# Attention values per head ahead of the probabilities, in a hybrid decoder layer on one core

## The chip, the core and the metric

The kernel runs on one core of a Trainium2 chip. It is timed in device microseconds for one execution; the time is the median over several runs. One further execution was recorded by the hardware profiler, and all rows below are from it. TensorE is called PE here (PEld its weight loads), VectorE DVE, ScalarE ACT, GpSimd POOL, and SyncE, which issues most transfers, SP.

## The reference

One decoder layer for 1024 tokens of width 1024, in float32. An input projection feeds two mixers: a retention with 8 heads of 64, and a sparse attention with 8 heads of 64 over a shared latent of 128 numbers for each token. An indexer scores all keys of each token and picks its 256 best; the attention is a softmax over these alone. Both mixers go through one output projection, a residual with its norm, a gated feed-forward part, and a gated embedding. What the change touches is the attention's values:

```python
probs = jax.nn.softmax(logits, axis=-1)               # 128 queries x keys, for each head
o_lat = jnp.einsum('bthk,btkc->bthc', probs, kv_sel)  # latent outputs: 128 numbers for each head
...
y_dsa = jnp.einsum('bshc,hcd->bshd', o_lat, w_uv[i])  # 64 numbers for each head
mix = jnp.concatenate([y_ret, y_dsa], axis=-1) @ w_out[i]
```

Since both products are linear, the latents can just as well be multiplied by `w_uv` first and the probabilities applied to the result.

## The kernel before

All data stay on the chip's SBUF where they can; the program is written out for each engine by hand, and semaphores order the engines. It has three parts: projection, indexer and retention (to some 470 us), the attention loop, and the feed-forward part, a dense stream of PE products to the end.

**The loop.** It has 64 steps, t = 8b + h, for 8 blocks b of 128 queries and 8 heads h, and some steps more for what lags behind (`TAIL`). Block b sees b + 1 key blocks of 128. In a step, PE makes the logits of step t (two passes, high and low part of the keys), transposes the probabilities of step t − 2 (`prob_transposes`), and multiplies those of step t − 3 by the latents (`prob_values`, line 917): one float32 product for each key block, which the PE runs as two passes. DVE masks the logits and takes the row maximum (`mask_logits`, L2034); ACT makes the exponents with their row sums (`exponent`) and copies the transposed probabilities out of PSUM (`read_probs`, L1433), into one of two buffers PT.

After each half block of four heads the latent outputs are copied by ACT (`read_latent`, L1439), and `head_values` (L927) multiplies them by `w_uv`, whose tile WUV is padded with zeros so that two heads land in one 128-column output. DVE scales the result by the reciprocal row sums (`read_head_values`, L2041 and L2045) into YD. After the second half PE transposes YD (`y_transposes`, L934), ACT copies it into YDT, and the output projection (`out_projection`, L982, 16 passes of 512 columns) follows 7 steps behind the block's last head. ACT, POOL and SP then add the stored retention half, normalize the row block and add it to the residual rows XR (two buffers, loaded by SP), and PE transposes the normalized rows for the feed-forward part (`ffn_transposes`, L992).

**What stands beside it.** DVE runs rounds of the top-k selection (L1891 to L1894, with two drains of the engine in each) for later blocks behind its masks, a fixed number in each block:

```python
BESIDE = {0: 2, 1: 4, 2: 5, 3: 6, 4: 8, 5: 9, 6: 9}
```

In block 0, PE makes some transposes of the identity that nobody reads (`keep_clock(7, 12 if t == 2 else 3)`, L716). In block 7 ACT and DVE split the first feed-forward rows and weights into high and low parts (`first_gate_lo`, L2088).

**Order.** Each engine does its instructions in the order written: a loop over t calls each function at a fixed lag, `at_block(t, lag)` for once a block and `at_half(t, lag)` for once a half block. `YDT` and PSUM banks 6 and 7 are single: who writes them next waits on the semaphore of the last reader.

## Time and profile before

| what | value |
|---|---|
| time, median of 3 runs | 1487.19 us (1485.62 to 1487.53) |
| span of the profiled execution | 1482.2 us; the runs are 3.4 to 5.3 us above it |
| PE busy | 1425.8 us (96%) |
| PEld busy | 1170.3 us (79%) |
| DVE busy | 1073.9 us (72%) |
| ACT busy | 630.9 us (43%) |
| POOL busy | 329.8 us (22%) |
| instructions | 19698 |

The span runs from the first to the last instruction of the profiled execution; the profile gives no other time for that execution. A busy share is an average over all stages: which engine sets the pace in a stage is read from that stage. PE products are pipelined, so one instruction lasts longer than the distance to the next one; what a pass costs in a dense stretch is the distance of starts.

### The profile page before, as it was taken

The page shows a single profiled execution, that of the slowest core. Times are in us where ns is not written, and L with a number is a line of the kernel's source. Part 1 is how long each engine was busy: PE and PEld are TensorE (multiplying, and loading weights), DVE is VectorE, ACT ScalarE, POOL GpSimd, SP SyncE. Part 2 cuts the span into 40 slices and gives each one's busy share as a digit, 9 for nine tenths or more (in the row PEclk, how much of TensorE's full clock was granted, in tenths as well). Part 3 has the DMA queues.
Part 4 walks back from the last instruction along what each step waited for, and adds up shares of the span by engine and source line. Part 5 has one row for each costly group of instructions (what it writes and reads, how often), then busy time and mean ns, then how long its engine had stood idle before and what let it go on. Part 6 is the DMA issues. An engine that isn't in the chain of part 4 may idle for free.

```text
span 1482.2 us, 19698 instructions
## 1 busy us (share of the span) xinstructions
PE 1425.8 (96%) x7119; PEld 1170.3 (79%) x7119; DVE 1073.9 (72%) x1552; ACT 630.9 (43%) x1237; POOL 329.8 (22%) x392
## 2 busy tenths in 40 slices
PE   7999999999899899999999999999999999999998
PEld 7887888887676667887678888888887888888886
DVE  5749988999897768984496777777777665556543
ACT  5444543317625656666342222222222555443211
POOL 3544557603611445544000000000000000000000
PEclk9999999999999999999999999999999999999999
DMA  6322223227133011113314555555546977662111
GB/s 207 79 54 81 80 82 111 85 79 249 51 128 121 30 57 54 61 44 91 81 57 142 170 170 171 170 170 171 170 160 219 333 240 233 222 226 101 58 57 43
DMA packets 138256, 189.30 MB, mean 128 GB/s; under 512 B 13872, under 2 KB 76720, under 8 KB 138160
## 3 DMA queue, kind: packets, MB, share of 16 engines
q1 hardware_dynamic: 121328, 152.44, 32.1%
q10 hardware_dynamic: 16832, 35.61, 6.3%
q8 instruction: 57, 0.93, 0.3%
q14 instruction: 39, 0.32, 0.1%
HBM read 130.34 MB, written 57.67 MB: 127 GB/s over the span
## 4 chain that ended last, share of the span: by engine, by line
PE 76%; DVE 7%; issue 5%; ACT 4%; DVEq 3%; POOL 3%; DMA 1%; SPq 0%; ACTq 0%; POOLq 0%
PE ps L708 20%; PE ps L709 20%; PE ps L710 20%; PE ps L982 4%; PE ps L917 3%; DVE sc L1878 2%; DVEq L1894 2%; PE ps L908 2%; DVEq L1892 1%; PE ps L880 1%; PE ps L927 1%; DMA raw<-in_w_in 1%; PE ps L836 1%; PE ps L900 1%; PE ps L834 1%
## 5 line engine op out<-in xcount | busy, mean ns | idle before, releaser
L2464 POOL TENSOR_TENSOR smf<-smf,sml 128x1 f32<-128x1 f32 x16 | 9.1, 581 | 742.4 <-DVE smf L2345 628.3
L1891 DVE MAX8 m<-sc 128x8 f32<-128x640 f32 (+5 forms) x176 | 162.1, 921 | 10.1 <-issue 2.0
L1893 DVE MATCH_REPLACE8 sc<-m,sc 128x640 f32<-128x640 f32 (+5 forms) x176 | 159.6, 907 | 1.1 <-issue 0.9
L708 PE MATMUL ps<-bh,ah 128*128 128x512 f32 x308 | 120.7, 392 | 2.8 <-DVE u2b L2202 2.8
L710 PE MATMUL ps<-bh,al 128*128 128x512 f32 x308 | 120.3, 391 | 0.0
L709 PE MATMUL ps<-bl,ah 128*128 128x512 f32 x308 | 120.3, 391 | 0.0
L708 PE MATMUL ps<-wbh,xth 128*128 128x512 f32 (+1 forms) x320 | 119.2, 372 | 0.0
L709 PE MATMUL ps<-wbl,xth 128*128 128x512 f32 (+1 forms) x320 | 118.2, 369 | 0.0
L710 PE MATMUL ps<-wbh,xtl 128*128 128x512 f32 (+1 forms) x320 | 118.1, 369 | 0.0
L2292 DVE TENSOR_TENSOR al<-ra,ah 128x512 fp32r<-128x512 f32 x77 | 53.2, 691 | 72.8 <-ACT ah L1634 72.4
L708 PE MATMUL ps<-th,ssh 128*128 128x512 f32 x240 | 93.6, 390 | 1.9 <-DVE u2b L2178 1.2
L709 PE MATMUL ps<-tl,ssh 128*128 128x512 f32 x240 | 93.4, 389 | 0.0
L710 PE MATMUL ps<-th,ssl 128*128 128x512 f32 x240 | 93.4, 389 | 0.0
L2470 POOL TENSOR_TENSOR wbl<-raw,wbh 128x512 fp32r<-128x512 f32 (+1 forms) x56 | 70.5, 1264 | 91.1 <-ACT wbh L1252 91.0
L1634 ACT CAST ah<-ra 128x512 fp32r<-128x512 f32 x77 | 47.8, 620 | 100.2 <-DMA rb<-down_sums 51.2
L917 PE MATMUL ps<-pt,ckv 128*128 128x128 f32 x576 | 75.1, 276 | 0.4
L1511 ACT CAST ssh<-ss 128x2048 fp32r<-128x2048 f32 x20 | 38.3, 1914 | 79.3 <-DVE ss L2154 79.3
L917 PEld LDWEIGHTS ps<-pt,ckv 128*128 128x128 f32 x576 | 69.8, 192 | 1.3 <-issue 0.9
L708 PEld LDWEIGHTS ps<-bh,ah 128*128 128x128 f32 x308 | 58.2, 189 | 15.3 <-DVE u2b L2202 3.2
L710 PEld LDWEIGHTS ps<-wbh,xtl 128*128 128x128 f32 x320 | 61.2, 191 | 10.4
L709 PEld LDWEIGHTS ps<-wbl,xth 128*128 128x128 f32 x320 | 61.2, 191 | 9.0
L708 PEld LDWEIGHTS ps<-wbh,xth 128*128 128x128 f32 x320 | 61.3, 192 | 8.9
(320 smaller groups left out, 3762.1 us busy)
## 6 DMA issues: line engine op xcount, KB each, us to landing
raw<-in_w_in SPq DMA_DIRECT2D x49, 256.0 KB, 3.0
wt<-in_w_ffn_down SPq DMA_DIRECT2D x44, 256.0 KB, 7.2
down_sums<-wt ACTq DMA_DIRECT2D x44, 256.0 KB, 5.0
ra<-hidden_sums SPq DMA_DIRECT2D x44, 256.0 KB, 2.9
...
```

What stands on the lines that cost most here:

```text
L708: pe.matmul(o, ah, wh, start=start, stop=False, skip_group_check=resumes)
L709: pe.matmul(o, ah, wl, start=False, stop=False, skip_group_check=resumes)
L710: return pe.matmul(o, al, wh, start=False, stop=stop, skip_group_check=resumes)
L908: m = pe.transpose(pair(2)[:, j * P:(j + 1) * P], LM[t % 3][:, j * P:(j + 1) * P], ID)
L917: m = pe.matmul(bank(6)[:, (h % 4) * P:(h % 4 + 1) * P], CKV[:, j, :], PT[t % 2][:, j * P:(j + 1) * P], start=(j == 0), stop=(j == b))
L982: m = pe.matmul(pair(2)[:, ds], YDT[:, k, :], WO[:, k, ds], start=(k == 0), stop=(k == NP - 1))
L1511: sc.copy(SSH[slot][:, :, :, :], SS[slot][:, :, :, :]).then_inc(s["a_gh"], 1)
L1634: sc.copy(AH[i][:, :], RWA[i][:, :]).then_inc(s["a_dhh"], 1)
L1891: v.max(M8[:, :], sc_b)
L1893: v.match_replace(sc_b, M8[:, :], sc_b, PICKED)
L2292: v.tensor_tensor(lo[i][:, :], raw[i][:, :], hi[i][:, :].bitcast(F32), ALU.subtract)\
L2470: g_.tensor_tensor(WBL[c % 2][:, k, 0:w], RAW[raw_slot(n)][:, 0:w], WBH[c % 2][:, k, 0:w].bitcast(F32), ALU.subtract).then_inc(s["p_wlo"], 1)
```

## The change

The 128 latents of each key block are multiplied by `w_uv` of all heads once, in steps 2 to 7 of the loop (`block_values`: 128 tokens times 8 heads of 64, 512 columns, in PSUM bank 6 or 7), in place of the identity transposes; ACT copies each result into a tile VT (`read_values`). WUV and its zero padding on POOL go; WUVR comes by one load.

`prob_values` then works for a pair of heads at every second step. Each head's values, 64 columns of VT, are the stationary operand, the probabilities (PT, now three buffers) the moving one; the first head's output stands in partitions 0 to 63 and the second's in 64 to 127, and their passes alternate. The output has the transposed form that the output projection wants, so `head_values`, `read_latent`, `y_transposes` and `read_y` go.

As the queries are now along the columns, the reciprocal row sums must be transposed too: `sum_roots` on DVE spreads each head's reciprocals over 64 columns, into YDT; `sum_transposes` transposes two such tiles for a half block, behind the products in the same bank; `read_sums` on ACT copies the result back into YDT; `scale_values` on DVE multiplies the products by it, into YDT again. `sum_roots` waits for the output projection of the block before, the last reader of YDT.

The output projection follows 5 steps behind the block's last head, not 7, and what comes after it moves with it. XR has one buffer, whose load SP issues when the rows of the block before are normalized and stored. `first_gate_lo` moves three steps later, `sum_row(1, 0)` waits for it; CKVT moves, and the unread output of the square, JB, becomes uint8.

```diff
-    CKVT = sb("ckvt", [P, S], 164)
+    CKVT = sb("ckvt", [P, 2, S], 24)
...
-    WUV = sb("wuv", [P, H, P], 68)
+    WUVR = sb("wuvr", [P, H, HD], 126)
+    VT = [sb(f"vt{j}", [P, H * HD], a) for j, a in enumerate((128, 130, 132, 8, 10, 68, 70, 204.5))]
...
-    XR = [sb(f"xr{i}", [P, D], 44 + 4 * i) for i in range(2)]
+    XR = sb("xr", [P, D], 44)
...
-    PT = [sb(f"pt{i}", [P, S], 120 + 4 * i) for i in range(2)]
-    OTS = [sb(f"ots{i}", [P, 512], 128 + 2 * i) for i in range(2)]
-    YD = sb("yd", [P, 512], 132)
+    PT = [sb(f"pt{i}", [P, S], a) for i, a in enumerate((120, 124, 48))]
...
-    ADD_LAG, SQ_LAG, FN_LAG, FT_LAG = 9, 10, 11, 12
+    NPAIRS = STEPS // 2
+    OUT_LAG = 5
+    ADD_LAG, SQ_LAG, FN_LAG, FT_LAG = (OUT_LAG + i for i in (2, 3, 4, 5))
...
+    VALUES_AT = {2: (0, 1), 3: (2, 3), 4: (4,), 5: (5,), 6: (6,), 7: (7,)}
+
+    def value_bank(j):
+        return bank(6 if j in (1, 3) else 7)
+
+    def pairs_done(t):
+
+        return t // 2 + 1
...
+            if b >= 1:
+                sp.wait_ge(s["st_x1"], 16 * b)
+                sp.wait_ge(s["a_fss"], b)
+                sp.wait_ge(s["fn_made"], b)
+                sp.dma_start(XR[:, :], x_t[:, b, :]).then_inc(load_xr, 16)
             if b + 1 < RT:
                 sp.wait_ge(s["a_mss"], b + 1)
                 sp.wait_ge(s["p_gm"], b + 1)
                 load_mix(b + 1)
             sp.wait_ge(s["x1_made"], b + 1)
-            sp.dma_start(x1_dram[b * P:(b + 1) * P, :], XR[b % 2][:, :]).then_inc(s["st_x1"], 16)
-            if b + 2 < RT:
-                sp.wait_ge(s["st_x1"], 16 * (b + 1))
-                sp.wait_ge(s["a_fss"], b + 1)
-                sp.wait_ge(s["fn_made"], b + 1)
-                sp.dma_start(XR[b % 2][:, :], x_t[:, b + 2, :]).then_inc(load_xr[b % 2], 16)
...
+        def block_values(j):
+
+            if j == 0:
+                pe.wait_ge(s["load_wuk"], 16 * 3)
+            if j >= 2:
+                pe.wait_ge(s["a_vt"], j - 1 if j < 5 else j)
+            c = j % 4 * P
+            pe.matmul(value_bank(j), CKVT[:, j // 4, c:c + P], WUVR[:, :, :].rearrange("p h d -> p (h d)"),
+                      start=True, stop=True).then_inc(s["t_vt"], 1)
...
-            if 2 <= t < H:
-                keep_clock(7, 12 if t == 2 else 3)
+            for j in VALUES_AT.get(t, ()):
+                block_values(j)
...
-        def prob_values(t):
-            b, h = divmod(t, H)
-            pe.wait_ge(s["a_tp"], tp_at[("tr", t)] + 1)
-            if t % 4 == 0 and t >= 4:
-                pe.wait_ge(s["a_ots"], t // 4)
+        def prob_values(m):
+
+            b, i = divmod(m, NP)
+            pe.wait_ge(s["a_tp"], tp_at[("tr", 2 * m + 1)] + 1)
+            g = m // 2
+            if m == 0:
+                pe.wait_ge(s["a_vt"], 4)
+            if m == 2:
+                pe.wait_ge(s["a_vt"], RT)
+            if m % 2 == 0 and g >= 2:
+                pe.wait_ge(s["v_ms"], g - 1)
             for j in range(b + 1):
-                m = pe.matmul(bank(6)[:, (h % 4) * P:(h % 4 + 1) * P], CKV[:, j, :], PT[t % 2][:, j * P:(j + 1) * P],
-                              start=(j == 0), stop=(j == b))
-            m.then_inc(s["t_pv"], 1)
-
-        def head_values(g):
-            pe.wait_ge(s["a_ots"], g + 1)
-            if g == 0:
-                pe.wait_ge(s["load_wuk"], 16 * (2 + H))
-            ms_free(("y", g))
-            for hh in range(4):
-                m = pe.matmul(bank(7)[:, hh // 2 * P:(hh // 2 + 1) * P], OTS[g % 2][:, hh * P:(hh + 1) * P],
-                              WUV[:, 4 * (g % 2) + hh, :], start=(hh % 2 == 0), stop=(hh % 2 == 1))
-            m.then_inc(s["t_ms"], 1)
-
-        def y_transposes(b):
-            ms_free(("yt", b))
-            for k in range(NP):
-                m = pe.transpose(bank(7)[:, k * P:(k + 1) * P], YD[:, k * P:(k + 1) * P], ID)
-            m.then_inc(s["t_ms"], 1)
+                for half, t in enumerate((2 * m, 2 * m + 1)):
+                    ins = pe.matmul(bank(6 + g % 2)[HALF[half], m % 2 * P:(m % 2 + 1) * P], VT[j][:, t % H * HD:(t % H + 1) * HD],
+                                    PT[t % 3][:, j * P:(j + 1) * P], start=(j == 0), stop=(j == b))
+            ins.then_inc(s["t_pv"], 1)
+
+        def sum_transposes(g):
+
+            pe.wait_ge(s["v_rs"], g + 1)
+            for i in range(2):
+                pe.transpose(bank(6 + g % 2)[:, (2 + i) * P:(3 + i) * P], YDT[:, 2 * (g % 2) + i, :], ID)
...
                 tp_free(("m0", b))
-                pe.wait_ge(s["a_ms"], ms_read(ms_at[("yt", b)])[0] + 1)
+                pe.wait_ge(s["v_ms"], 2 * (b + 1))
...
-            if t < STEPS and at_block(t - 1, 7) is None and at_block(t - 2, 7) is None:
+            if t < STEPS and at_block(t - 1, OUT_LAG) is None and at_block(t - 2, OUT_LAG) is None:
                 logits(t)
-            if t + 1 < STEPS and at_block(t - 1, 7) is not None:
+            if t + 1 < STEPS and at_block(t - 1, OUT_LAG) is not None:
                 logits(t + 1)
-            values_first = at_late(t - 1, FT_LAG) is not None
-            if values_first and 3 <= t <= STEPS + 2:
-                prob_values(t - 3)
             if 2 <= t <= STEPS + 1:
                 prob_transposes(t - 2)
-            if not values_first and 3 <= t <= STEPS + 2:
-                prob_values(t - 3)
-            if at_half(t, 4) is not None:
-                head_values(at_half(t, 4))
-            if at_block(t, 6) is not None:
-                y_transposes(at_block(t, 6))
-            if at_block(t, 7) is not None:
+            if at_half(t, 3) is not None:
+                sum_transposes(at_half(t, 3))
+            if t % 2 == 0 and 4 <= t <= STEPS + 2:
+                prob_values((t - 4) // 2)
+            if at_block(t, OUT_LAG) is not None:
                 if t + 1 < STEPS:
                     logits(t + 1)
-                out_projection(at_block(t, 7), 0)
-                out_projection(at_block(t, 7), 1)
-            if t == STEPS + 7:
+                out_projection(at_block(t, OUT_LAG), 0)
+                out_projection(at_block(t, OUT_LAG), 1)
+            if t == STEPS + OUT_LAG:
...
-            if t >= 2:
-                act.wait_ge(s["t_pv"], t - 1)
-            sc.copy(PT[t % 2][:, 0:keys], pair(2, keys)).then_inc(s["a_tp"], 1)
...
-        def read_latent(g):
-            act.wait_ge(s["t_pv"], 4 * (g + 1))
-            if g >= 2:
-                act.wait_ge(s["t_ms"], ms_at[("y", g - 2)] + 1)
-            sc.copy(OTS[g % 2][:, :], bank(6)).then_inc(s["a_ots"], 1)
-
-        def read_y(b):
-            act.wait_ge(s["t_ms"], ms_at[("yt", b)] + 1)
-            if b >= 1:
-                act.wait_ge(s["t_tp"], tp_at[("mx", b - 1)] + 1)
-            sc.copy(YDT[:, :, :], bank(7).rearrange("p (k c) -> p k c", k=NP)).then_inc(s["a_ms"], 1)
+            if t >= 3:
+                act.wait_ge(s["t_pv"], pairs_done(t - 3))
+            sc.copy(PT[t % 3][:, 0:keys], pair(2, keys)).then_inc(s["a_tp"], 1)
+
+        def read_values(j):
+            act.wait_ge(s["t_vt"], j + 1)
+            sc.copy(VT[j][:, :], value_bank(j)).then_inc(s["a_vt"], 1)
+
+        def read_sums(g):
+
+            b, half = divmod(g, 2)
+            act.wait_ge(s["t_pv"], 2 * (g + 1))
+            sc.copy(YDT[:, 2 * half:2 * half + 2, :], bank(6 + half)[:, 2 * P:4 * P].rearrange("p (k c) -> p k c", k=2)).then_inc(s["a_rs"], 1)
...
-            if at_block(t, 6) is not None:
-                read_y(at_block(t, 6))
+            for j in VALUES_AT.get(t, ()):
+                read_values(j)
             if at_half(t, 3) is not None:
-                read_latent(at_half(t, 3))
+                read_sums(at_half(t, 3))
...
-        def read_head_values(g):
+        def sum_roots(g):
             b, half = divmod(g, 2)
             c = (b % 2) * H + 4 * half
             dve.wait_ge(s["a_ex"], 4 * (g + 1))
             link(v.reciprocal(cols["rsum"][:, c:c + 4], cols["sum"][:, c:c + 4]))
-            dve.wait_ge(s["t_ms"], ms_at[("y", g)] + 1)
             if half == 0 and b >= 1:
-                dve.wait_ge(s["t_ms"], ms_at[("yt", b - 1)] + 1)
-            v.tensor_tensor(YD[:, half * 256:(half + 1) * 256].rearrange("p (h e) -> p h e", h=4),
-                            bank(7, 256).rearrange("p (h e) -> p h e", h=4),
-                            cols["rsum"][:, c:c + 4].unsqueeze(2).to_broadcast([P, 4, HD]), ALU.mult)\
+                dve.wait_ge(s["t_tp"], tp_at[("mx", b - 1)] + 1)
+            v.tensor_copy(YDT[:, 2 * half:2 * half + 2, :].rearrange("p k (h e) -> p (k h) e", h=2),
+                          cols["rsum"][:, c:c + 4].unsqueeze(2).to_broadcast([P, 4, HD])).then_inc(s["v_rs"], 1)
+
+        def scale_values(g):
+            half = g % 2
+            dve.wait_ge(s["a_rs"], g + 1)
+            y = YDT[:, 2 * half:2 * half + 2, :]
+            v.tensor_tensor(y, bank(6 + half, 256).rearrange("p (k c) -> p k c", k=2), y, ALU.mult)\
              .then_inc(s["v_ms"], 1)
...
-            if at_half(t, 5) is not None:
-                read_head_values(at_half(t, 5))
-            if at_block(t, 8) == RT - 1:
+            if at_half(t, 2) is not None:
+                sum_roots(at_half(t, 2))
+            if at_half(t, 4) is not None:
+                scale_values(at_half(t, 4))
+            if at_block(t, OUT_LAG + 1) == RT - 1:
+                dve.wait_ge(s["v_gl"], 1)
                 sum_row(1, 0)
...
-            if t == STEPS:
+            if t == STEPS + 3:
                 first_gate_lo()
-            if t == STEPS + 7:
+            if t == STEPS + OUT_LAG:
                 second_gate_lo()
...
-        g_.memset(WUV[:, :, :], 0.0).then_inc(s["p_zero"], 1)
```

## Rows read from the trace of the kernel before

**Rows 1.** Stretches: ends, length, PE, PEld, DVE, ACT, POOL, PEclk, DMA, GB/s.
```profile
473.80:484.40 10.60, 8.86 (x73) 8.20 (x73) 6.54 (x22) 7.93 (x29) 2.54 (x2) 1.00 0.00 0
484.40:503.40 19.00, 15.77 (x77) 10.04 (x76) 12.78 (x32) 10.68 (x30) 3.07 (x3) 1.00 0.01 1
503.40:527.60 24.20, 20.07 (x117) 14.46 (x116) 16.91 (x37) 15.10 (x38) 15.98 (x13) 1.00 0.20 66
527.60:555.40 27.80, 25.20 (x150) 18.49 (x149) 21.09 (x38) 17.82 (x39) 15.87 (x13) 1.00 0.16 57
555.40:586.30 30.90, 29.08 (x188) 23.41 (x187) 27.13 (x44) 19.65 (x39) 15.90 (x13) 1.00 0.16 52
586.30:620.10 33.80, 33.24 (x230) 28.01 (x229) 30.67 (x47) 22.74 (x40) 18.73 (x15) 1.00 0.14 48
620.10:656.90 36.80, 36.61 (x257) 31.40 (x256) 34.20 (x49) 25.79 (x44) 18.19 (x14) 1.00 0.13 45
656.90:707.60 50.70, 46.19 (x332) 39.34 (x330) 24.47 (x34) 33.72 (x51) 23.44 (x17) 1.00 0.32 94
707.60:1464.00 756.40, 749.75 (x3316) 616.97 (x3317) 502.34 (x664) 262.91 (x380) 10.03 (x18) 1.00 0.48 163
405.00:412.00 7.00, 4.89 (x16) 3.77 (x15) 6.86 (x6) 0.00 (x0) 4.38 (x3) 0.76 0.00 0
```

**Rows 2.** DVE in order of time: start, us, engine, line, operation, tiles, [idle before].
```profile
545.53 0.69 DVE L2034 CUSTOM_DVE_ANT_0 lm<-ps,sc 128x512 f32<-128x512 f32 x1 [0.18 <-issue]
...
548.91 0.69 DVE L2034 CUSTOM_DVE_ANT_0 lm<-ps,sc 128x512 f32<-128x512 f32 x1 [0.18 <-issue]
...
555.41 0.82 DVE L2034 CUSTOM_DVE_ANT_0 lm<-ps,sc 128x640 f32<-128x640 f32 x1 [3.30 <-PE ps L908]
...
621.36 0.42 DVE L2045 TENSOR_TENSOR yd<-ps,sml 128x256 f32<-128x256 f32 x1
...
698.65 4.79 DVE L2088 TENSOR_TENSOR wl<-wrf,wh 128x1024 fp32r<-128x1024 f32 x2 [3.40 <-ACT wh L1546]
```

**Rows 3.** PE by time, block 7: start, us to the last end.
```profile
690.24 1.95 PE L917 MATMUL ps<-pt,ckv 128*128 128x128 f32 x16
692.03 1.06 PE L927 MATMUL ps<-wuv,ots 128*128 128x128 f32 x8
692.92 1.04 PE L908 MATMUL ps<-tab,lm 128*128 128x128 f32 x8
```

**Rows 4.** Chain of waits, last output projection: start, us, what.
```profile
706.53 1.02 ACT ftr L1471
...
707.60 7.13 PE ps L982 x16
```

**Rows 5.** PE, retention scores, in time; tiled passes cut after 1, 2, 4.
```profile
383.09 0.39 PE L811 MATMUL ps<-rp 128*128 128x128 f32 x2
...
383.41 0.37 PE L822 MATMUL ps<-qkt 64*128 64x128 f32 x1
...
383.41 0.38 PE L822 MATMUL ps<-qkt 64*128 64x128 f32 x2
...
383.41 0.49 PE L822 MATMUL ps<-qkt 64*128 64x128 f32 x4
383.83 0.49 PE L834 MATMUL ps<-rst,qkt 128*128 128x128 f32 x2
384.15 0.61 PE L836 MATMUL ps<-rp,st 128*128 128x128 f32 x4
```

**Rows 6.** ACT by shape: line, tiles, count, busy us, mean ns, idle before.
```profile
L1401 ACT CAST qst<-aq 64x512 fp32r<-64x512 f32 x16 | 9.9, 618 | 0.2
...
L1439 ACT COPY ots<-ps 128x512 f32<-128x512 f32 x16 | 9.5, 591 | 0.8 <-PE ps L917 0.8
...
L1433 ACT COPY pt<-ps 128x128 f32<-128x128 f32 x8 | 2.1, 259 | 1.9 <-PE ps L908 1.8
```

**Rows 7.** POOL in order of time, rows of block 6.
```profile
689.34 2.37 POOL L2599 TENSOR_TENSOR mxs<-mxa,mxs 128x1024 f32<-128x1024 f32 x1 [7.71 <-ACT mxa L1455]
```

More of the change, by code:

```diff
@@ L279, in build @@
     load_rp = [[sem(f"load_rp{i}{h}") for h in "ab"] for i in range(2)]
-    load_xr = [sem(f"load_xr{i}") for i in range(2)]
+    load_xr = sem("load_xr")
     load_wr = [sem(f"load_wr{i}") for i in range(2)]
@@ L568, in _ @@
         row_gain(GPF, pre_ffn_g, "load_gain")
-        for b in range(2):
-            sp.dma_start(XR[b][:, :], x_t[:, b, :]).then_inc(load_xr[b], 16)
+        sp.dma_start(XR[:, :], x_t[:, 0, :]).then_inc(load_xr, 16)
         for b in range(RT):
@@ L1465, in ffn_square @@
             act.wait_ge(s["a_mss"], b + 1)
[L1466 removed]
+            sc.activation(JB[:, :], XR[:, :], ACT.Square, accum_out=cols["ssf"][:, b:b + 1])\
               .then_inc(s["a_fss"], 1)
@@ L1557, in _ @@
         act.wait_ge(s["v_y"], NP - 1)
-        sc.copy(CKVT[:, :], pair(0)).then_inc(s["a_nt"], 1)
+        sc.copy(CKVT[:, :, 0:512], pair(0).rearrange("p (h c) -> p h c", h=2)).then_inc(s["a_nt"], 1)
         read_ret(NP - 2)
```

78 lines of the change are left out of this document (30 added, 48 removed).

## The prediction

> **What bounds the kernel now.** I read the busy time of the engines block by block first. The change lies in the attention loop alone, 64 steps (8 query blocks of 8 heads) from 473.8 to the last output projection at 707.6 us. In [rows 1] TensorE (PE) is busy nearly all of blocks 5 and 6 (33.2 of 33.8 us, 36.6 of 36.8), and so a change that takes work from PE seems to pay in full. But VectorE (DVE) stands close behind: 30.7 and 34.2 us. DVE runs the rounds of the top-k selection of later blocks between its masks, and each round drains DVE twice: short gaps that are not counted as busy and can't be filled. The idle times of DVE say how much room is left: at the end of block 3 it waited 3.3 us for PE [rows 2], but in block 6 nothing but its own issue gaps is left, so 36.8 − 34.2 = 2.6 us over its 9 rounds, 0.29 a round, is DVE's own. Block 6 is bound by both engines at once. Only the last stretch (656.9 to 707.6) has DVE half idle, with ACT at 33.7 of 50.7 us. After it the program is one dense stream on PE (749.8 of 756.4 us), which starts when the last output projection ends: what the loop gains or loses there is shifted through to the end.
>
> **What PE is relieved of.** Passes of 128 columns cost 1.79 us for 16, or 0.112 each, the old head values 0.89 for a half block; transposes 0.11 ((1.04 − 0.27 for the last to end) / 7) [rows 3].
> - Removed: the probabilities times latents, two passes for each head and key block, 8 × 2 × 36 = 576, or 64.3 us; 16 head values, 14.2; 32 transposes of y, 3.5; 12 + 5 × 3 = 27 clock fillers, 3.0. Together 85.0.
> - Added: 8 block values of 512 columns, two passes each, at 0.446 (16 take 7.13 us in [rows 4]): 7.1. 32 transposes of the spread sums: 3.5. And the 32 paired products.
>
> The pairs are the disputed term, since no 64-column tile runs before. The nearest rows are the 64-row tiles of the retention scores [rows 5]: one pass lasts 0.37 us and two of different tiles together 0.38, so they run at once. But the two ordinary passes ahead of the four tiled ones take 0.32 us up to the next instruction, the tiled ones 0.42, the two after them 0.32: 1.06 for what would be 8 × 0.112 = 0.90 one after another. With two slots of 0.112 for the four tiled passes, 1.06 − 6 × 0.112 = 0.39 us goes to entering and leaving the tiled order, where the weights of the next kind can't be loaded under the running pass. A pair in block b has 4(b+1) passes in 2(b+1) slots: 0.224(b+1) + 0.39 us, and over 32 pairs 144 × 0.224 + 32 × 0.39 = 44.7 us. From both sides: no overlap makes it 77.0, overlap and no switch 32.3; I take 44.7, the row's own form. PE's net relief is then 85.0 − 55.3 = 29.7 us.
>
> The Trainium skill ("TensorEngine Tiling (Array Packing)", Key Properties) has it that tiles operate independently and that a change of tiling mode drains TensorE; the retention rows agree with both, at 0.39 us for in and out.
>
> **Where the relief goes.**
> - *Block 0 gets slower.* The fillers made no one wait. The block values do: the product of block j waits for the copy of an earlier one out of its bank, and that copy stands on ACT behind the copy of the probabilities, which waits for a transpose behind the product. From step 4 on a step is a closed chain: copy of probabilities 0.26, copy of values 0.59 [rows 6], weights and product 1.0, logits 0.23, transpose 0.28, hand-overs of 0.05 [rows 4]: 2.4 us where 10.6 / 8 = 1.3 were. Steps 2 and 3 have two values each: 3.2 and 3.3. The 4 casts of the queries (2.5 us, [rows 6]) stand on ACT in step 4 and stretch the chain by 1.5. Sum: 3.2 + 3.3 + 4 × 2.4 + 1.5 − 0.8 (the last copies, which block 1 doesn't wait for) = 16.8, against 10.6: +6.2. There PE waits up to some 2 us at once, and after such an idle time, in the stretch from 405 us of [rows 1], the granted clock was at its lower level (1.2 GHz) for a while: a mean of 0.76 over 7.0 us, so 0.24 × 7.0 = 1.7 us of work lost. Bounds 0 and 1.7; I take 0.8. Block 0: +7.
> - *Blocks 1 to 6.* The floor is DVE: its busy time, 0.29 for each round, and 0.7 more per block, as the spread copy (128x256, at most the 0.42 of [rows 2]) is new and the scaling stays. To this comes a new wait. The copy of half 0 writes the tile that the output projection of the block before reads; it stands in DVE's order after the mask of step 5, and that projection (7.1 us) is issued in step 4. Before, DVE went on with rounds during the projection; now the copy holds the rounds and masks behind it until the projection ends. PE, ahead by now, starts it when the mask of step 3 is done, and up to the copy DVE has left: one round and two masks in block 1 and 3, two rounds in 2, three in blocks 4 to 6. With rounds of 2.5 to 2.8 us the stall is about 5.2, 2.9, 3.1, 0.3, 0.1 and 0; 1.8 more in block 1 for the late block values and 0.8 in block 2 for the transpose behind the projection. So 12.8 + 1.2 + 0.7 + 7.0 = 21.7 for block 1 (19.0 before), 16.9 + 1.5 + 0.7 + 3.7 = 22.8 (24.2), 21.1 + 1.7 + 0.7 + 3.1 = 26.6 (27.8), 27.1 + 2.3 + 1.0 = 30.4 (30.9), 30.7 + 2.6 + 0.8 = 34.1 (33.8), 34.2 + 2.6 + 0.7 = 37.5 (36.8). Sum 173.1 against 172.5: +0.6. PE's relief of some 3 to 7 us a block ends in waiting for DVE.
> - *Last stretch.* Here DVE has room. PE's 46.2 us lose the products (3 × 1.56 + 8 × 1.79 = 19.0 become 2.0 + 4 × 2.2 = 10.8), three head values 2.7 and the y transposes 0.9, get 0.5 of sum transposes, and as PE waits for DVE in block 6, another 2.4 (one logits, two transposes) is done before: 32.5. What ends the waits now is ACT, in its order. An exponent or a copy of 1024 columns takes about 1.0 us (as the copy of rows ahead of the last projection in [rows 4]), and I count for each place what of one or two of them PE can't cover: the first exponent 1.8, 0.6 in step 60, 1.3 after the projection of block 6, 1.7 and 1.7 around the rows of block 5, 0.9 for the last probabilities, 1.2 for the rows of block 6 (as now). 9.2 of waits, so 41.7 where 50.7 were: −9.0. Bounds: 34 (only the first wait stays) and 46 (no overlap, below).
> - *Nothing:* the single row buffer. Its load is issued when the rows of the block before are done, and GpSimd first makes two sums of 2.4 us [rows 7]; without that cover it costs a load per block, some 3 us on GpSimd, which waits for ACT most of the time. The first split of the gate weights (4.8 us of DVE, [rows 2]) moves under the last projection, 7.1 us; uncovered it would delay the gate products by its rest.
>
> **Sum.** +7.0 + 0.6 − 9.0 = −1.4, on the profiled execution's 1482.2 us of span; the median of the runs, 1487.19, is 5.0 above the span, which I leave as it is. Forecast: 1485.8.
>
> **Rivals.**
> 1. *The tiles don't overlap.* For: no row shows column tiles, and here both tiles stream from the same 128 partitions, where row tiles have their own. Against: the pairs of [rows 5]. A pair is then 4(b+1) × 0.112 + 0.39. From block 4 on PE is level with DVE again (24 to 28 us of work become 28 to 34), so projections start later and the copies stall: 1 us each, 3 us; the last stretch has 4 × 1.8 + 1.6 = 8.8 us more on PE, half of it beside ACT's waits: −4.6 instead of −9.0. Price 7.4: 1493, slower.
>    The Trainium skill ("TensorE: Matmul & The Clock Gate", The mechanism) says that weight loads overlap running products only where the row group differs, and column tiles share theirs; at the price of this rival. In this trace the untiled passes load under one another in the same rows (0.112 a pass), and no row shows it for column tiles.
> 2. *DVE doesn't wait for the projection.* If PE gets further ahead, or the mask of step 5 later, than I count, the 11 us of stalls in blocks 1 to 3 shrink, by 8 at most: 1478. For: DVE idled as long there already [rows 1, 2]. Against: the copy's place in the order.
> 3. *PE is the bound after all*, and its relief pays wherever DVE lets it: DVE's floors without a stall and 34 us in the last stretch: 7 − 11 − 16 = −20, 1467.
> 4. *The change doesn't do what it says:* 64-column passes run as ordinary ones, no overlap and no switch. Then the products cost as before, 64 us; the last stretch gains only the head values and its tail, 5, and the time is 1489.
>
> **Chances.** Forecast 0.62 (its own range 1479 to 1491), rival 1 0.17, rival 2 0.13, rival 3 0.04, rival 4 0.04. About 0.2%, 3 us, is what a measurement of this kernel can tell from no change. Of the forecast's 0.62 I give 0.25 to faster (below 1484.2), 0.28 to the same and 0.09 to slower, as the sum is small against its terms. With the rivals: faster 0.25 + 0.13 + 0.04 = 0.42, same 0.28 + 0.02 + 0.02 = 0.32, slower 0.09 + 0.15 + 0.02 = 0.26. The range runs from rival 2's time less some to rival 1's and a little over: 1474 to 1494.
>
> **What would show it.** Tile pairs starting within 10 ns of each other and two slots of 0.112 for four passes; block 0 at 16 to 18 us; DVE waiting for the end of the projections in blocks 1 to 3 with the copy as the waiting instruction; block 6 at 37 to 38 us with PE idle; the last projection starting about 41 us after the first mask of block 7. Wrong: block 0 below 14 us, no such waits on DVE, PE still without gaps in blocks 4 to 6, or the passes of a pair one after another.

## The result, and the profile after

The changed kernel takes 1493.7 us (median of 5 runs, 1492.45 to 1494.11) where the kernel before takes 1487.19 us: a ratio of 1.0052, interval [1.0039, 1.0066]. The ratio is an estimate over the fast runs, so it is not quite the quotient of these two medians (1.0044). The kernel is slower, inside the range, on the other side of the forecast.

Busy time by stretch of the kernel after, with the columns of [rows 1]; the stretches again run from the first mask of a block to that of the next, and the eighth to the last output projection:

```profile
473.80:493.80 20.00, 14.30 (x54) 7.66 (x54) 7.35 (x25) 11.60 (x37) 2.52 (x2) 0.91 0.00 0
493.80:515.33 21.53, 16.23 (x80) 9.24 (x80) 13.35 (x34) 12.04 (x34) 9.55 (x8) 0.97 0.08 24
515.33:541.16 25.83, 21.97 (x103) 13.09 (x103) 19.54 (x38) 15.69 (x37) 17.94 (x14) 0.83 0.18 63
541.16:569.11 27.95, 22.20 (x139) 13.59 (x137) 21.52 (x41) 17.49 (x37) 15.71 (x13) 1.00 0.17 57
569.11:600.11 31.00, 24.96 (x172) 17.23 (x167) 27.50 (x47) 19.05 (x38) 16.03 (x13) 1.00 0.15 52
600.11:635.54 35.43, 30.16 (x228) 21.76 (x227) 31.85 (x49) 21.64 (x38) 18.75 (x14) 1.00 0.17 60
635.54:672.19 36.65, 29.95 (x221) 21.12 (x220) 32.85 (x50) 23.23 (x38) 15.75 (x12) 1.00 0.14 44
672.19:713.83 41.64, 34.26 (x290) 25.56 (x289) 23.23 (x35) 30.39 (x47) 15.99 (x13) 1.00 0.31 92
```

PE is no longer busy throughout blocks 5 and 6 (30.2 of 35.4 us, 30.0 of 36.7), and nothing has become shorter by it but the last stretch. Against [rows 1]: block 0 +9.4 us, blocks 1 to 6 +6.0, the last stretch −9.1: +6.2 for the loop (240.0 us where 233.8 were). The span of the profiled execution grew by 8.8 us (1491.0 against 1482.2). The other 2.5 lie behind the last projection, around one place of the feed-forward part that the change doesn't touch:

```profile
1157.01 0.80 PE L703 MATMUL ps<-bh,ah 128*128 128x512 f32 x1 [4.04 <-DVE u2b L2194]
```

Before, the same wait was 2.78 us, so 1.3 us are this wait; the rest may be the granted clock around it, 0.77 in the 15 us from 1150.0 where it was 0.89 in the same 15 us before. In the 18 other kernels profiled below the time from the last projection to the end lies between 773.1 and 778.9 us, without order (774.6 before, 777.2 here), so I don't count it to the change.

The waits of DVE in the loop (who waits, for whom; us in total, times, longest):

```profile
DVE ydt L2032 <- PE ps L977: 22.2, 7, 5.4
DVE lm L2022 <- PE ps L898: 13.9, 10, 3.1
DVE ydt L2039 <- ACT ydt L1433: 8.1, 3, 5.9
```

The spread copy (L2032) does wait for the projection (L977), 22.2 us in all: 5.42, 3.53, 4.20, 1.38, 1.32, 1.27 and 5.07 in blocks 1 to 7.

Block 0 after, in order of time:

```profile
482.36 1.12 PE L879 MATMUL ps<-wuvr,ckvt 128*128 128x512 f32 x2 [0.47 <-ACT vt L1427]
...
485.12 0.24 ACT L1423 COPY pt<-ps 128x128 f32<-128x128 f32 x1
485.26 0.58 ACT L1427 COPY vt<-ps 128x512 f32<-128x512 f32 x1
...
485.90 1.24 PE L879 MATMUL ps<-wuvr,ckvt 128*128 128x512 f32 x2 [2.11 <-ACT vt L1427]
...
488.68 1.86 PE L879 MATMUL ps<-wuvr,ckvt 128*128 128x512 f32 x2
```

The chain of the prediction: copy of probabilities, copy of values, product. After PE's 2.11 us of waiting, and one product more, the two passes that took 1.12 us take 1.86: the granted clock, 0.91 in the mean of the block, is 0.58 from 488.0 to 490.6 us, so mostly at its lower level, 1.2 GHz.

The end of block 0 is another matter:

```profile
490.75 0.29 DVE L2022 CUSTOM_DVE_ANT_0 lm<-ps,tri 128x128 f32<-128x128 f32 x1 [2.95 <-PE ps L898]
490.80 0.28 PE L898 MATMUL ps<-keys_lo,ftrz 128*128 128x256 f32 x1
...
491.31 1.08 DVE L1879 MAX8 m<-sc 128x8 f32<-128x896 f32 x1
...
492.54 1.08 DVE L1881 MATCH_REPLACE8 sc<-m,sc 128x896 f32<-128x896 f32 x1
493.80 0.42 DVE L2022 CUSTOM_DVE_ANT_0 lm<-ps,tri 128x256 f32<-128x256 f32 x1 [0.18 <-issue]
```

The logits for the first mask of block 1 are done at 491.08, but that mask starts at 493.80, as DVE scales a half block and makes a whole round first.

Around the projection of block 4, in block 5 after:

```profile
611.39 1.53 PE L922 MATMUL ps<-pt,vt 128*64 128x128 f32 x24
611.47 0.96 DVE L2022 CUSTOM_DVE_ANT_0 lm<-ps,sc 128x768 f32<-128x768 f32 x1 [0.18 <-PE ps L906]
...
612.48 0.94 ACT L1414 ACTIVATE lm<-lm,sml 128x768 f32<-128x768 f32 x1 [0.89 <-DVE sml L2022]
...
612.86 0.50 PE L897 MATMUL ps<-keys_hi,qst 128*128 128x512 f32 x1
...
613.41 0.78 ACT L1423 COPY pt<-ps 128x768 f32<-128x768 f32 x1
...
614.24 7.13 PE L977 MATMUL ps<-wo,ydt 128*128 128x512 f32 x16 [0.42 <-ACT pt L1423]
...
619.11 0.96 DVE L2022 CUSTOM_DVE_ANT_0 lm<-ps,sc 128x768 f32<-128x768 f32 x1 [0.18 <-issue]
...
621.45 0.95 POOL L2562 MEMSET qz_last<- 128x1024 f32 x1
...
621.48 1.06 DVE L2032 COPY ydt<-sml 128x256 f32<-128x256 f32 x1 [1.32 <-PE ps L977]
...
625.22 0.96 DVE L2022 CUSTOM_DVE_ANT_0 lm<-ps,sc 128x768 f32<-128x768 f32 x1 [0.18 <-issue]
```

Two things are to be seen. The pair's 24 passes take 1.47 us up to the next instruction: the tiles overlap. And the projection does not start when the mask of step 3 (611.47) is done, but 1.8 us later: PE first makes the logits of step 5 (612.86 to 613.82), and the last 0.42 us are a wait for the copy of the probabilities (613.41), which frees the bank that the projection writes and stands on ACT behind the exponent of that mask (612.48). So the spread copy (621.48) comes late, and the mask of step 6 at 625.22, 6.1 us after that of step 5.

### The profile page after: what moved, and what is told of

Read it like the earlier page. It is cut to its first block, busy times and chain, and to the rows that moved or that the text cites. A ratio compares the mean times of both kernels' runs of the same rounds, so it can differ in the third digit from the quotient of the medians.

```text
span 1491.0 us, 19378 instructions
## 1 busy us (share of the span) xinstructions
PE 1406.3 (94%) x6980; PEld 1127.2 (76%) x6980; DVE 1078.0 (72%) x1568; ACT 628.6 (42%) x1237; POOL 327.2 (22%) x391
## 4 chain that ended last, share of the span: by engine, by line
PE 72%; DVE 9%; issue 5%; DVEq 5%; ACT 5%; POOL 3%; DMA 1%; SPq 0%; ACTq 0%; POOLq 0%
PE ps L703 20%; PE ps L704 20%; PE ps L705 20%; PE ps L977 4%; DVEq L1882 3%; DVE sc L1866 2%; DVEq L1880 2%; DVE lm L2022 1%; DVE m L1879 1%; ACT pt L1423 1%; PE ps L922 1%; PE ps L868 1%; PE ps L906 1%; ACT lm L1414 1%; DMA raw<-in_w_in 1%
## 5 line engine op out<-in xcount | busy, mean ns | idle before, releaser
L704 PEld LDWEIGHTS ps<-bl,ah 128*128 128x128 f32 x308 | 58.6, 190 | 12.0
L705 PEld LDWEIGHTS ps<-bh,al 128*128 128x128 f32 x308 | 58.4, 190 | 12.2
```

What stands on the lines that cost most here:

```text
L704: pe.matmul(o, ah, wl, start=False, stop=False, skip_group_check=resumes)
L705: return pe.matmul(o, al, wh, start=False, stop=stop, skip_group_check=resumes)
```

## The experiments

Block lengths in us, read from the order of DVE's masks and the last projection's start in one profiled execution each; the median, and the ratio to the kernel before on the same chip with its interval. The kernel before was timed again with each group of runs (medians from 1485.1 to 1486.0), so rows are compared by their ratios:

| kernel | 0 | 1 | 2 | 3 | 4 | 5 | 6 | last | loop | time | ratio |
|---|---|---|---|---|---|---|---|---|---|---|---|
| before | 10.6 | 19.0 | 24.2 | 27.8 | 30.9 | 33.8 | 36.7 | 50.7 | 233.8 | 1487.19 | |
| after | 20.0 | 21.5 | 25.8 | 28.0 | 31.0 | 35.4 | 36.7 | 41.6 | 240.0 | 1493.7 | 1.0052 [1.0039, 1.0066] |
| e1 | 20.0 | 23.2 | 27.1 | 26.6 | 30.0 | 33.9 | 36.6 | 41.6 | 238.9 | 1491.98 | 1.0055 [1.0039, 1.0071] |
| e2 | 12.3 | 25.9 | 29.6 | 28.8 | 31.0 | 35.4 | 36.7 | 43.0 | 242.7 | 1493.93 | 1.0058 [1.0044, 1.0073] |
| e12 | 12.3 | 28.2 | 29.9 | 27.5 | 30.0 | 33.9 | 36.6 | 43.2 | 241.5 | 1490.34 | 1.0039 [1.0025, 1.0053] |
| e4 | 20.0 | 24.0 | 25.8 | 28.0 | 31.0 | 35.4 | 39.4 | 50.8 | 254.5 | 1506.61 | 1.0140 [1.0122, 1.0159] |
| g1 | 20.0 | 21.8 | 25.8 | 27.9 | 31.0 | 35.4 | 36.6 | 43.3 | 241.9 | 1492.96 | 1.0052 [1.0039, 1.0066] |
| g2 | 14.5 | 23.7 | 27.5 | 27.4 | 30.9 | 33.9 | 36.6 | 43.2 | 237.6 | 1487.15 | 1.0018 [1.0009, 1.0027] |
| g3 | 14.0 | 24.6 | 28.2 | 27.4 | 30.0 | 33.9 | 36.6 | 41.6 | 236.2 | 1487.17 | 1.0019 [1.0010, 1.0028] |
| g4 | 11.1 | 19.0 | 24.2 | 27.8 | 30.9 | 33.8 | 36.7 | 50.7 | 234.3 | 1485.56 | 1.0004 [0.9995, 1.0013] |
| h1 | 20.0 | 21.7 | 25.9 | 26.6 | 30.0 | 33.9 | 36.6 | 41.6 | 236.2 | 1487.33 | 1.0017 [1.0005, 1.0028] |
| h2 | 20.1 | 22.0 | 26.2 | 27.8 | 30.6 | 34.5 | 37.4 | 42.6 | 241.1 | 1492.81 | 1.0056 [1.0039, 1.0072] |
| h3 | 11.4 | 24.4 | 28.5 | 27.7 | 30.6 | 34.6 | 37.4 | 44.2 | 238.7 | 1489.91 | 1.0032 [1.0019, 1.0046] |
| h4 | 11.5 | 22.3 | 26.2 | 27.0 | 30.6 | 34.6 | 37.4 | 44.2 | 233.7 | 1483.66 | 0.9996 [0.9982, 1.0010] |
| i1 | 20.1 | 21.8 | 25.9 | 26.6 | 30.0 | 33.9 | 36.4 | 43.2 | 237.7 | 1490.12 | 1.0036 [1.0022, 1.0051] |
| i4 | 19.9 | 20.1 | 25.4 | 28.4 | 29.9 | 33.8 | 37.2 | 43.9 | 238.5 | 1490.34 | 1.0045 [1.0029, 1.0061] |
| i3 | 11.5 | 21.0 | 25.4 | 28.4 | 30.7 | 33.7 | 37.2 | 45.0 | 232.8 | 1482.21 | 0.9979 [0.9969, 0.9989] |
| r1 | 20.0 | 21.3 | 27.8 | 29.4 | 35.2 | 39.4 | 40.0 | 53.5 | 266.5 | 1520.62 | 1.0243 [1.0220, 1.0265] |
| r2 | 11.4 | 20.1 | 25.4 | 29.5 | 30.9 | 33.9 | 36.3 | 41.6 | 229.2 | 1479.9 | 0.9964 [0.9951, 0.9977] |
| r3 | 11.4 | 21.1 | 27.5 | 26.6 | 30.0 | 33.9 | 36.3 | 41.6 | 228.4 | 1479.75 | 0.9963 [0.9952, 0.9974] |

The sums in this table hold one thing that no edit made. In after, e1, e2, e12, g1, g2, g3 and h1 the last stretch has the same code; it took 41.6 us in four of them, at a granted clock of 1.00, and 43.0 to 43.3 in the other four (e2, e12, g1, g2), at 0.96. In g1 the clock is 0.63 from 704 to 708 us, behind a wait of PE of 1.4 us; in after the same wait stands there, and the clock is 1.00. How often a kernel meets either was not measured, so 1.6 us in a loop sum mean nothing by themselves. In e4, e12, g2, g3, h2, h3 and r1 the time lay clearly outside what either branch of the expectation gave.

**The copy's wait (e1).** The spread copy of half 0 goes to unused columns of a mask tile:

```diff
+        if half == 0 and 1 <= b <= 5:
+            return LM[2][:, 768:1024].rearrange("p (k c) -> p k c", k=2)
...
-            if half == 0 and b >= 1:
+            if half == 0 and b > 5:
                 dve.wait_ge(s["t_tp"], tp_at[("mx", b - 1)] + 1)
-            v.tensor_copy(YDT[:, 2 * half:2 * half + 2, :].rearrange("p k (h e) -> p (k h) e", h=2),
+            v.tensor_copy(spread(g).rearrange("p k (h e) -> p (k h) e", h=2),
```

> The changed kernel with one edit: for half 0 of blocks 1 to 5 the reciprocals are spread into an unused part of a mask tile, not into the tile that the output projection reads, and ScalarE's copy back waits for the projection (which it has already waited for by then). Theory A, the copy's wait holds the rounds and masks behind it: VectorE's waits of 5.4, 3.5, 4.2, 1.4 and 1.3 us for the projection go, the rounds run beside it again, and mask 6 of blocks 1 to 5 comes about 2.5, 0.3, 2.7, 1.7 and 2.6 us earlier; 1484 us where 1493.7 was. Rival, the eight block values in block 0 are the loss and VectorE would wait for the logits behind the projection anyway: the wait moves to mask 6, 1491 to 1494.

Blocks 3 to 5 won 4.0 us, and blocks 1 and 2 lost 2.9. These two blocks by the view of stretches:

```profile
493.79:517.00 23.21, 18.17 (x77) 9.93 (x78) 13.35 (x35) 12.15 (x34) 9.54 (x8) 0.86 0.06 20
517.00:544.09 27.09, 21.82 (x107) 12.92 (x108) 19.48 (x38) 15.69 (x37) 17.98 (x14) 0.88 0.19 62
```

The granted clock (third column from the end) is 0.86 and 0.88. Neither theory had that; the time, 1491.98, is the rival's.

**The values out of block 0 (e2), and both (e12).**

```diff
-    VALUES_AT = {2: (0, 1), 3: (2, 3), 4: (4,), 5: (5,), 6: (6,), 7: (7,)}
+    VALUES_AT = {2: (0,), 3: (1,)}
+    VALUES_LATE = {9: (2,), 10: (3,), 17: (4,), 18: (5,), 23: (6,), 25: (7,)}
...
+            for j in VALUES_LATE.get(t, ()):
+                block_values(j)
```

The late values are issued behind `prob_values`, into the transposes' bank.

> The changed kernel with one edit: only the values of key blocks 0 and 1 are made in block 0; those of 2 to 7 are made two in each of blocks 1 to 3, in the transposes' bank, behind the products of a pair. Theory B, the closed chain of the values in block 0 is the loss (20.0 us where 10.6 were) and takes the clock down behind it: block 0 falls to 13 to 14 us, the granted clock of blocks 0 to 2 stays near 1.00, blocks 1 to 3 pay 0.5 to 1 us each; 1488 us. Rival, the copy's wait is the loss and what is won in block 0 is lost again waiting: 1492 to 1494.

> Both edits together. If the two losses are separate they add: 1478 to 1481 us, faster than the kernel before by the 9 us that the last stretch gained less what stays of block 0. If they share a floor (VectorE's own work in blocks 4 to 6) the sum is smaller than the parts: 1482 to 1486.

Block 0 fell by 7.7 us, as theory B had it, and blocks 1 and 2 grew by 8.1: the rival's time, by another way. In e12 they grew by 10.7; its block 1:

```profile
485.74:513.90 28.16, 23.61 (x81) 12.93 (x82) 13.53 (x35) 13.32 (x36) 9.56 (x8) 0.68 0.06 19
```

**The clock (g1 to g4).** Fillers are transposes of the identity into a bank that is free there (g2 and g3, which stand on e12, have those of before in block 0 too):

```diff
+            if t in range(8, 24):
+                keep_clock(1, 2)                # g3: 4
             if 2 <= t <= STEPS + 1:
                 prob_transposes(t - 2)
+            if t in range(8, 24):
+                keep_clock(1, 2)                # g3: 4
```

> The changed kernel with one edit: 4 transposes of the identity that nobody reads (0.11 us each at the full clock) in each step of blocks 1 and 2, into a bank that is free there. Theory C, PE now has gaps, and after them the granted clock stays at 1.2 GHz for some us: the clock of blocks 1 and 2 goes from 0.97 and 0.83 to 1.00, and most of the 0.03 x 21.5 + 0.17 x 25.8 = 5 us comes back, less what the fillers themselves hold up: 1489 to 1491. Rival, those stretches wait for VectorE whatever PE's clock is: 1493 to 1495, with the clock at 1.00.

> Values spread over blocks 0 to 3, reciprocals spread apart, and fillers: those of the kernel before in block 0 and 4 in each step of blocks 1 and 2. Without fillers the granted clock was 0.74, 0.68 and 0.84 in blocks 0 to 2, and (1 - clock) x length sums to 17 us. Theory C: the clock is near 1.00, block 1 falls from 28.2 to 20 to 22 us, block 2 from 29.9 to 25; 1477 to 1481. Rival, the low clock is only what waiting looks like, and the two edits save nothing: 1489 to 1491.

> As the last, with 8 fillers in each step of blocks 1 and 2 (0.9 us a step where PE had some 0.6 us of idle time). Theory C: if 4 leave the clock low in places, this is better by what is left of it, 1475 to 1480; if 4 are enough, the 4 more hold PE up, 1480 to 1484. Rival: 1491 and more.

> The kernel before with one edit: its 27 fillers in block 0 are gone. Theory C: the clock falls in block 0 and what follows, and 3 to 8 us are lost, 1489 to 1493. Rival, the fillers did nothing there, as the prediction had it (3.0 us of PE time that no one waited for): 1485 to 1486.

```profile
493.71:515.48 21.77, 18.91 (x111) 12.20 (x112) 13.36 (x35) 12.04 (x34) 9.57 (x8) 1.00 0.07 23
515.48:541.31 25.83, 22.18 (x137) 14.24 (x136) 19.51 (x38) 15.70 (x37) 17.96 (x14) 1.00 0.19 63
```

These are blocks 1 and 2 of g1: the clock is at 1.00 where it was 0.97 and 0.83, and the lengths are those of after to 0.3 us. In the kernel after as it is, the low clock in blocks 1 and 2 costs nothing; the rival was right. But where both waits are taken away it costs: block 1 of g2, at 1.00, takes 23.7 us where e12 took 28.2 at 0.68, block 2 takes 27.5 for 29.9. As g2 has fillers in block 0 too, which took 2.1 us more there, 4.7 us are left over blocks 0 to 2. The same low clock is free while another engine ends the wait, and dear once PE does: in these two blocks DVE's masks waited 20.4 us for PE in e12, and 14.5 in g2. With g3's fillers the two blocks are 0.9 and 0.8 us longer than in g2, and the masks wait 16.4 us: there they hold PE up. g4 has a clock of 0.57 in block 0 and loses 0.5 us in the loop: the 27 fillers of before were all but without effect, as the prediction had it.

**The copy's wait at the full clock (h1).** e1 with the fillers of g1.

> Reciprocals spread apart (as in e1_spread_apart), and 4 fillers in each step of blocks 1 and 2. Without the fillers blocks 3 to 5 won 4.0 us, and blocks 1 and 2 lost 3.0 with the granted clock at 0.86 and 0.88. If the low clock took these 3.0 us, blocks 1 and 2 come back to 21.5 and 25.8 us or below: 1488 to 1489. If they wait for something else (logits behind the projection), they stay at 23.2 and 27.1: 1491 to 1492.

Against g1, which has the same fillers, blocks 3 to 5 are shorter by 1.4, 1.0 and 1.6 us: the price of the stall there, 4.0 us. Blocks 1 and 2 are what they were. Against e1, which differs by the fillers alone, they are 2.7 us shorter, at 1.00 and 0.93 where the clock was 0.86 and 0.88: without the copy's wait the fillers are worth that much. The masks of steps 5, 6 and 7 of block 1 in h1:

```profile
501.10 0.42 DVE L2034 CUSTOM_DVE_ANT_0 lm<-ps,tri 128x256 f32<-128x256 f32 x1
508.41 0.42 DVE L2034 CUSTOM_DVE_ANT_0 lm<-ps,tri 128x256 f32<-128x256 f32 x1 [4.24 <-PE ps L912]
510.67 0.42 DVE L2034 CUSTOM_DVE_ANT_0 lm<-ps,tri 128x256 f32<-128x256 f32 x1 [1.82 <-PE ps L904]
```

The copy's 5.42 us are gone, and in their place the mask of step 6 waits 4.24 us for a transpose (L912), which reads the mask tile that this mask writes again and stands behind the projection on PE; then the mask of step 7 waits for its logits (L904) behind all that follows on PE.

**Logits between the projection's halves (h2).**

```diff
-            if t + 1 < STEPS and at_block(t - 1, OUT_LAG) is not None:
-                logits(t + 1)
...
                 out_projection(at_block(t, OUT_LAG), 0)
+                if t + 2 < STEPS:
+                    logits(t + 2)
                 out_projection(at_block(t, OUT_LAG), 1)
```

> As h1_apart_fillers, and the logits of one more step are issued between the two halves of the output projection. Theory D, with the projection at step 4 the whole loop stands for 7.1 us in each block, as the logits of step 6 queue behind it: the mask of step 6 comes up to 3.5 us earlier, blocks 1 to 3 shrink by 2 to 3 us each, blocks 4 to 6 by up to 1; 6 to 8 us below h1_apart_fillers. Rival, VectorE is at its floor or waits for the probabilities' chain instead: within 2 us of it.

4.9 us more in the loop, 1.0 of them in the last stretch: theory D falls. The mask of step 6 waits for the transpose, not for the logits, as h1's row shows, and the logits in between put that transpose off: the longest of these waits grew from 4.2 to 4.5 us in block 1 and from 4.5 to 4.8 in block 2.

**What the values cost (h3, h4).** As in e2, on h2, in steps 9, 11, 17, 19, 25, 27; the values of key blocks 0 and 1 come ahead of the wait for the last keys, and the fillers start in step 3. h4 leaves the six late values out and takes those of key blocks 0 and 1 in their place; it serves for the time alone.

> As h2_projection_in_halves, with the values of key blocks 0 and 1 made ahead of the wait for the last keys and those of 2 to 7 in steps 1 and 3 of blocks 1 to 3, where VectorE runs a round. Block 0 at 11 to 12 us where 20.0 were, blocks 1 to 3 longer by at most 0.5 each: 7 us below h2_projection_in_halves. Rival, the gain of block 0 is lost again in blocks 1 to 3, as in e2_values_spread: within 2 us of it.

> As h3_values_spread_halves, with the values of key blocks 2 to 7 left out: those of 0 and 1 are used in their place. It prices what is left of the six values: the same time as h3 within 1 us if VectorE's rounds hide them, 3 us or more below it if not.

Block 0 takes 11.4 us, 8.6 less. In the transposes' bank the six values cost 2.2, 2.3 and 0.6 us in blocks 1 to 3 (h3 against h4): 5.1 of the 8.6.

**The other blocks, and the order of side work (i1, i4).** i1 takes the spread tile apart in blocks 6 and 7 too; i4 moves `mix_square` of ScalarE to the end of its step and `scale_values` of a half 0 behind the rounds.

> As h1_apart_fillers, with the spread reciprocals apart in blocks 6 and 7 too. If the copy's wait still holds these two (1.3 and 5.1 us of VectorE), block 6 falls from 36.6 to 35.5, its floor, and the last stretch from 41.6 to 37 to 40: 1483 to 1486 where h1 had 1487.3. Rival, the last stretch waits for ScalarE's order: it keeps 41.6, and only block 6 gives 1 us.

> As i1_apart_all_blocks, with two moves in the order: ScalarE's square of the mixed rows, which waits for GpSimd's sum, goes from the head of its step to the end, and VectorE's scaling of a first half behind the rounds of its step. Theory E, blocks 1 and 2 took 4.4 us more than before since at step 6 and 7 the exponent stands behind that square and the round behind the scaling, which waits for ScalarE (1.8 us a block): blocks 1 and 2 come from 47.6 us to 43 to 45; 2 to 4 us below i1. Rival, the projection between steps 5 and 6 sets their length: within 1 us of i1.

i1: block 6 gives 0.2 us; the last stretch gives nothing and takes 43.2 us at a clock of 0.96, as g1 and e12 do at that clock with the copy's wait still in place (41.6 in after and h1, at 1.00). The rival, ScalarE's order, fits: of PE's waits in the last stretch of after 5.8 us end with ACT and 0.4 with DVE, and in i1 DVE no longer waits 5.1 us for the projection but 19.8 us for ACT, where it was 13.2. i4: blocks 1 and 2 give 2.1 us and block 3 takes 1.8: theory E falls, work only moved over an edge.

**The values in a bank of their own (i3, r2, r3).** The logits of blocks 1 to 3 leave bank 3 free; the order of the first two values and the fillers are those of h3:

```diff
+    VALUES_LATE = {9: (2,), 11: (3,), 17: (4,), 19: (5,), 25: (6,), 27: (7,)}
+    COPY_LATE = {10: (2,), 12: (3,), 18: (4,), 20: (5,), 26: (6,), 28: (7,)}
+    def value_bank(j):
+        return bank(7, 512) if j == 0 else bank(6, 512) if j == 1 else bank(3, 512)
```

> As i4_order_of_side_work, with the values of key blocks 0 and 1 ahead of the wait for the last keys, and those of 2 to 7 one by one in a bank of the logits that is free in blocks 1 to 3, away from the transposes' chain. In the transposes' bank they cost 5.0 us in blocks 1 to 3 (h3 against h4) where block 0 won 8.6. If it was the chain that they lengthened, they cost 1 to 2 us there: 6 to 8 us below i4, 1474 to 1478, faster than the kernel before. If PE or ScalarE has no time for them in those blocks, 3 to 4 us below i4.

> As i3_values_free_bank, with the two moves in the order of side work in blocks 0 to 2 alone. In i4 they won 2.1 us in blocks 1 and 2 and lost 2.5 in blocks 3, 6 and 7 against i1. If that is their doing and not chance, blocks 3 and 6 come back to 26.6 and 36.4 us: 1479 to 1480, 5 to 6 us below the kernel before. Rival, a round only moves over the edge between blocks 2 and 3 and nothing is won: 1482.

> As r2_order_early_blocks, with the two moves in block 1 alone (step 6 and 7 there). In r2 block 1 took 20.1 us where h1 had 21.7, with one key block's values more to make, but block 3 took 29.5 where i1 had 26.6. If the moves in block 2 pushed work over the edge into block 3, block 2 is 26 us here and block 3 27 to 27.5: 1478 to 1479. If block 3's two values are what costs there, nothing changes: 1480.

i3's blocks 1 to 3 take 74.7 us with the six values, i4's 73.9 without: 0.8 us for what cost 5.1 in the transposes' bank. It was the chain, not the work. (Block 4 of i3 is 0.9 us longer as well; its spread copy fell beside a GpSimd instruction and took 1.19 us for 0.29.) r2 (the moves of i4 in blocks 1 and 2 alone) and r3 (in block 1 alone) differ in which block holds the time, 75.0 and 75.2 us over blocks 1 to 3: those moves are worth nothing there, as r3's rival had it. r2 met its expected time, but not by block 3, which took 29.5 us and not 26.6: its last stretch is 3.3 us shorter than i3's, at a granted clock of 1.00 where i3 had 0.92, and block 6 is 0.9 shorter. Both are faster than the kernel before: r3 takes 1479.75 us, ratio 0.9963 [0.9952, 0.9974].

**The projection's place (r1).** i1 with `OUT_LAG = 7`.

> As i1_apart_all_blocks, with the output projection 7 steps behind a block's last head, as in the kernel before, and not 5. Theory F, blocks 1 and 2 took 47.6 us, 4.5 more than before, since the projection now stands between the masks of steps 5 and 6 with two steps of the block still to come: they come down to 43 to 45 us, and 1486 to 1488 in all, or below. Rival, the place is without weight there: 47 to 48 us, and 1490 as i1.

```profile
ACT ydt L1446 <- PE ps L984: 62.3, 7, 10.7
```

Inconclusive: 49.1 us for blocks 1 and 2, and the others longer too, as ScalarE's `read_sums` (L1446), which waits for the projection (L984) before it writes YDT, now holds its engine: 62.3 us in the waits of ACT, which the kernel before did not have. The place can't be changed alone.

## Why the prediction failed, step by step

**Right.** The tiles overlap, and entering and leaving costs less than taken: by the rows of block 5 some 0.27 us, an estimate (0.80 for six transposes of 0.11 ahead of the pair, and 1.47 less 12 slots of 0.112), where I took 0.39. The fillers were without use, g4. The single row buffer cost nothing: none of GpSimd's seven additions to it waited for its load. In blocks 4 to 6 PE's relief ended in waiting, with 1.2 to 2.7 us a block directly for DVE and 3.8 to 3.9 for ACT, whose exponents wait for DVE's masks.

**Right in part by luck.** The last stretch: −9.0 forecast, −9.1 measured. The waits are mostly for ACT, as I had it. But PE is busy for 34.3 us where I took 32.5, and idle for 7.4 where I took 9.2: the two errors cancel. And at the clock of 0.96 that g1 met with the same code, it would have been −7.4.

**Rival 1** is refuted, though its time, 1493, is next to the measured one: that is chance. Pairs of 28 and 32 passes, in time, after:

```profile
661.72 1.75 PE L922 MATMUL ps<-pt,vt 128*64 128x128 f32 x28
663.40 0.50 PE L897 MATMUL ps<-keys_hi,qst 128*128 128x512 f32 x1
...
696.78 1.97 PE L922 MATMUL ps<-pt,vt 128*64 128x128 f32 x32
698.68 0.50 PE L897 MATMUL ps<-keys_hi,qst 128*128 128x512 f32 x1
```

and in e4, which has the heads in turn:

```diff
-            for j in range(b + 1):
-                for half, t in enumerate((2 * m, 2 * m + 1)):
+            for half, t in enumerate((2 * m, 2 * m + 1)):
+                for j in range(b + 1):
```

> The changed kernel with one edit: in a pair all passes of the first head come first and then all of the second, so that neighbours in the queue lie in the same 64 columns. If the two halves run at once only as neighbours, a pair of block 7 takes 32 slots of 0.112, 3.6 us, where it takes 16: the last stretch grows by 5 us, blocks 4 to 6 by 1 us each, 1500 us. If 64-column passes are cheap by themselves (half the price of a full one, whatever stands beside), nothing changes: 1494.

```profile
682.42 2.89 PE L922 MATMUL ps<-pt,vt 128*64 128x128 f32 x28
685.24 0.50 PE L897 MATMUL ps<-keys_hi,qst 128*128 128x512 f32 x1
...
689.44 3.33 PE L922 MATMUL ps<-pt,vt 128*64 128x128 f32 x32
692.70 0.50 PE L897 MATMUL ps<-keys_hi,qst 128*128 128x512 f32 x1
```

From 28 to 32 passes the time to the next instruction grows by 0.22 us side by side, 0.055 a pass, and by 0.44 in turn, 0.11 a pass. The halves run at once only as neighbours in the queue, and without that the loop is 14.4 us longer (e4), twice the 7.4 that the rival named. The Trainium skill ("TensorE: Matmul & The Clock Gate", The mechanism), which I had cited for this rival, also has products start and end in the order of the queue; e4 agrees with that. Its rule that weight loads overlap only where the row group differs, as I read it for that rival, would have left the pairs of after without overlap; they show 28 passes with their loads in 1.68 us, and the measurement decides.

**Failed: "Block 0: +7".** It is +9.4. The chain was the right one, and by e2 it is what made the block long (12.3 us with two values in it). It was not too short either: the mask of step 7 starts at 490.75, 16.95 us after the first of the block, where the sum had 17.6 for its steps and 0.8 for the clock. What failed is its last term, −0.8 for copies "which block 1 doesn't wait for". In their place 3.05 us lie between the last mask of block 0 and the first of block 1, all of it DVE's own: that mask, a scaling and a round (2.7 us of the 10.6 before were such an end too). The sum had no DVE in block 0.

**Failed: "Blocks 1 to 6: +0.6"**, measured +6.0, in two parts.
- The term of the stalls in blocks 3 to 6. I let PE start the projection "when the mask of step 3 is done"; in these blocks it starts 1.4 to 2.0 us later, behind the logits of step 5 and, in blocks 3 to 5, 0.4 to 0.6 us of waiting for ACT's copy. The spread copy's waits were 4.2, 1.4, 1.3 and 1.3 us where I took 3.1, 0.3, 0.1 and 0: 4.7 us more in all, where I missed the six blocks by 5.4. h1 shows the price of the whole wait in blocks 3 to 5, 4.0 us.
- Blocks 1 and 2 took 47.4 us where I took 44.5 and the kernel before 43.1. Block 1 is near my sum (21.5 for 21.7), block 2 is not (25.8 for 22.8). My stalls there (5.2 and 2.9) were near the measured 5.4 and 3.5, but they aren't the cause: without them (h1) the blocks keep their length, as the mask's wait for the transpose behind the projection takes their place. I had 0.8 us for that in block 2 alone.

Of the 4.2 us that blocks 1 and 2 are longer than before, some 1.6 belong to block 3. The last instruction of the selection in block 2 took 2.33 us beside an addition of GpSimd, and 0.63 before:

```profile
538.39 2.37 POOL L2603 TENSOR_TENSOR xr<-xr,mxa 128x1024 f32<-128x1024 f32 x1
538.91 2.33 DVE L1888 TENSOR_SCALAR sc<-sc 128x896 f32<-128x896 f32 x1
541.16 0.68 DVE L2022 CUSTOM_DVE_ANT_0 lm<-ps,sc 128x512 f32<-128x512 f32 x1
...
542.48 0.69 DVE L2022 CUSTOM_DVE_ANT_0 lm<-ps,sc 128x512 f32<-128x512 f32 x1 [0.64 <-PE ps L898]
```

It puts off the first mask of block 3, by which block 2 is measured, but the second mask waits for PE all the same. Blocks 1 to 3 together took 75.3 us, 71.0 before and 74.2 without the copy's wait (h1). What is left is not the clock (g1), nor the order of side work (i4). That the projection now stands in the middle of the block, with a chain of transposes, copies and products to be built up again behind it, is argued from h1's rows; r1 could not show it, and it stays open.

**The base.** I left 5.0 us between the profiled execution and the median. In the runs of after the time lies 1.7 us above the same run's span (1492.69 and 1491.0), so the profiled execution of before was one of some 1484 us, not one of 1487. It moves no term of the sum. The loop's 6.2 us are near the 6.5 by which the medians differ.
